# A convolution stage between two pointwise layers: loads before shift copies, an early PSUM move, taps under the gate, partial sums on GpSimd, and variance sums by token

### What does this kernel compute?

```python
def layer_norm(x, g, b):
    mu = jnp.mean(xf, axis=-1, keepdims=True)
    xc = xf - mu
    var = jnp.mean(xc * xc, axis=-1, keepdims=True)
    y = xc * lax.rsqrt(var + LN_EPS) * g + b

def conformer_conv(x, w_pw1, b_pw1, w_dw, b_dw, ln_g, ln_b, w_pw2, b_pw2):
    h = x @ w_pw1 + b_pw1
    a, gate = jnp.split(h, 2, axis=-1)
    h = a * jax.nn.sigmoid(gate)
    h = lax.conv_general_dilated(h, w_dw[:, None, :], window_strides=(1,),
        padding=[(CONV_WIDTH - 1, 0)], feature_group_count=D_MODEL, ...) + b_dw   # 31 taps, depthwise
    h = jax.nn.silu(layer_norm(h, ln_g, ln_b))
    return h @ w_pw2 + b_pw2
```

### What does the change do?

The sync engine issues the loads of pw2's first two chunks before it waits for the third convolved tile's gate. ScalarE moves the first convolved tile before the last sigmoid. VectorE does three taps between scaling and gating (in all steps but the first), multiplies before it makes `w_lo`, and has done ten taps a step in place of nine; in the last step three more taps stand ahead of `w_lo`. GpSimd adds six of the eight tiles of `conv_out` into one, so the mean takes three products in place of eight, all after the last taps. The variance sums are made by token (one column each, `conv_out`'s squares as the stationary operand), so root and reciprocal work on 128x4, and four products with the identity spread the result over a PSUM bank again, which the scaling reads.

```diff
-TAPS_A_CHUNK = 9
+TAPS_A_CHUNK = 10
+TAPS_UNDER_GATE = 3
...
+    ln_root_t = small[:, 32:36]
+    ln_inv_t = small[:, 10:14]
...
+    conv_total = tmp[:, 5, :]
...
         for m, j in enumerate(CONV_ON_PE):
+            if m == 2:
+                stream("pw2", w_pw2, 0, 1)
             sp.wait_ge(conv_gated, m + 1)
...
-            if m == 2:
-                stream("pw2", w_pw2, 0, 1)
         stream("pw2", w_pw2, 1)
...
+                pool.wait_ge(conv_moved, 1)
+                pool.wait_ge(conv_summed, 1)
+                nc.gpsimd.tensor_tensor(conv_total, conv_out[:, CONV_ON_PE[0], :], conv_out[:, CONV_ON_DVE[0], :],
+                                        ALU.add).then_inc(conv_total_made, 1)
+                added = 1
+                for on_pe, j in ((True, 1), (False, 1), (True, 2), (True, 3)):
+                    pool.wait_ge(conv_moved if on_pe else conv_summed, j + 1)
+                    pool.wait_ge(conv_total_made, added)
+                    part = conv_out[:, (CONV_ON_PE if on_pe else CONV_ON_DVE)[j], :]
+                    nc.gpsimd.tensor_tensor(conv_total, conv_total, part, ALU.add).then_inc(conv_total_made, 1)
+                    added += 1
...
-        layer("pw1", gate_in_place("pw1", ACT.Sigmoid, "b_pw1"), norm=True)
+        def conv_move(m):
+            act.wait_ge(conv_done, m + 1)
+            nc.scalar.activation(conv_out[:, CONV_ON_PE[m], :], ps[:, 4 + m % 2, :], ACT.Identity,
+                                 bias=col("b_dw", CONV_ON_PE[m])).then_inc(conv_moved, 1)
+
+        def pw1_finish(i, s, gate=gate_in_place("pw1", ACT.Sigmoid, "b_pw1")):
+            if isinstance(i, int) and i == KD // 2 - 1 and s:
+                conv_move(0)
+            gate(i, s)
+
+        layer("pw1", pw1_finish, norm=True)
         high_part("pw2", 0, 1)
-        for m, j in enumerate(CONV_ON_PE):
-            act.wait_ge(conv_done, m + 1)
-            nc.scalar.activation(conv_out[:, j, :], ps[:, 4 + m % 2, :], ACT.Identity, bias=col("b_dw", j))\
-                .then_inc(conv_moved, 1)
+        for m in range(1, len(CONV_ON_PE)):
+            conv_move(m)
...
-        nc.scalar.activation(rms_b[:, :], ps[:, 6, :], ACT.Sqrt, scale=1.0 / D_MODEL, bias=eps_ln)\
+        nc.scalar.activation(ln_root_t, ps[:, 6, 0:ST], ACT.Sqrt, scale=1.0 / D_MODEL, bias=eps_ln)\
             .then_inc(ln_root, 1)
...
         for c in range(KD):
             gate(c)
+            if c:
+                taken = taps_until(taken + TAPS_UNDER_GATE)
+            gated(c)
+            if c + 1 == KD:
+                taken = taps_until(taken + TAPS_UNDER_GATE)
             if c + 2 < KD:
                 low(name, c + 2)
             else:
                 low("pw2", c + 2 - KD)
-            gated(c)
-            until = TAPS_A_CHUNK * (c + 1) if c + 1 < KD else n_taps
-            for n in range(taken, until):
-                tap_of(CONV_ON_DVE[n // CONV_WIDTH], n % CONV_WIDTH)
-            taken = until
+            taken = taps_until(TAPS_A_CHUNK * (c + 1) if c + 1 < KD else n_taps)
...
         dve.wait_ge(ln_root, 1)
-        then(nc.vector.reciprocal(rms_b[:, :], rms_b[:, :]))
+        nc.vector.reciprocal(ln_inv_t, ln_root_t).then_inc(ln_inv, 1)
         dve.wait_ge(centred, KD)
+        dve.wait_ge(ln_rows, 1)
         for j in range(KD):
-            nc.vector.tensor_tensor(conv_out[:, j, :], conv_out[:, j, :], rms_b[:, :], ALU.mult)\
+            nc.vector.tensor_tensor(conv_out[:, j, :], conv_out[:, j, :], ps[:, 5, :], ALU.mult)\
                 .then_inc(ln_scaled, 1)
...
         for m in range(1, len(CONV_ON_PE)):
             tile_taps(m)
-            add_to_mean(CONV_ON_PE[m - 1], start=m == 1)
-            if m >= 2:
-                add_to_mean(CONV_ON_DVE[m - 2])
-        add_to_mean(CONV_ON_PE[-1], stop=True).then_inc(mean_rows, 1)
+        pe.wait_ge(conv_total_made, len(CONV_ON_PE) + len(CONV_ON_DVE) - 3)
+        nc.tensor.matmul(ps[:, 7, :], ones[:, :], conv_total, start=True, stop=False)
+        pe.wait_ge(conv_summed, len(CONV_ON_DVE))
+        nc.tensor.matmul(ps[:, 7, :], ones[:, :], conv_out[:, CONV_ON_DVE[-1], :], start=False, stop=False)
+        pe.wait_ge(conv_moved, len(CONV_ON_PE))
+        nc.tensor.matmul(ps[:, 7, :], ones[:, :], conv_out[:, CONV_ON_PE[-1], :], start=False, stop=True)\
+            .then_inc(mean_rows, 1)
 
         for j in range(KD):
             pe.wait_ge(squares_ready, KD * norm_no["ln"] + j + 1)
-            nc.tensor.matmul(ps[:, 6, :], ones[:, :], tmp[:, 4 + j % 2, :], start=j == 0, stop=j == KD - 1)\
-                .then_inc(ln_sums, 1)
+            for c in range(ST):
+                ins = nc.tensor.matmul(ps[:, 6, c:c + 1], tmp[:, 4 + j % 2, P * c:P * (c + 1)], ones[:, 0:1],
+                                       start=j + c == 0, stop=j == KD - 1, skip_group_check=True)
+            ins.then_inc(ln_sums, 1)
+        pe.wait_ge(ln_inv, 1)
+        rows_of(ln_inv_t, 5, ln_rows)
         out_layer("pw2", "up1", (ln_y_hi, ln_y_lo))
```

More of the change, by code:

```diff
@@ L320, in build @@
     ln_root = semaphore("ln_root")
+    ln_inv = semaphore("ln_inv")
+    ln_rows = semaphore("ln_rows")
+    conv_total_made = semaphore("conv_total_made")
     ln_hi = semaphore("ln_hi")
@@ L1224, in _, with taps_until @@
         taken = 0
+        def taps_until(until):
+            for n in range(taken, until):
+                tap_of(CONV_ON_DVE[n // CONV_WIDTH], n % CONV_WIDTH)
+            return until
         for c in range(KD):
             gate(c)
+            if c:
[3 more added lines that the diff above has]
+                taken = taps_until(taken + TAPS_UNDER_GATE)
             if c + 2 < KD:
```

### What does the profiler show before the change?

How to read it: one execution, slowest core, us unless ns; L and a number is a source line. 1 busy time by engine, 2 the same in 40 slices (tenths; PEclk the granted TensorE clock), 3 DMA queues, 4 the chain that set the end, 5 groups by cost and what they waited for, 6 DMA issues and landing times.

```text
span 2682.8 us, 30280 instructions
## 1 busy us (share of the span) xinstructions
PE 2547.7 (95%) x11680; PEld 2006.8 (75%) x11680; DVE 1054.3 (39%) x1579; ACT 710.5 (26%) x912; POOL 996.0 (37%) x322
## 2 busy tenths in 40 slices
PE   7998999989999999889999999999999889999998
PEld 5766787667788888547888877788887656788886
DVE  4473714647422315765223210422311365523311
ACT  2333223322222222132222222222222353222221
POOL 3321243212444343004443444344443564444442
PEclk9999999989999999999999999999999898999999
DMA  4221122202222232412222233322224001222222
GB/s 144 100 79 63 63 97 100 79 28 75 94 94 94 87 102 94 118 57 82 94 98 90 87 117 114 122 94 94 80 96 168 32 1 48 80 102 101 79 95 77
DMA packets 42033, 235.83 MB, mean 88 GB/s; under 512 B 5344, under 2 KB 5344, under 8 KB 21472
## 3 DMA queue, kind: packets, MB, share of 16 engines
q1 hardware_dynamic: 41808, 232.60, 25.2%
q10 hardware_dynamic: 144, 2.10, 0.2%
HBM read 222.86 MB, written 6.29 MB: 85 GB/s over the span
## 4 chain that ended last, share of the span: by engine, by line
PE 80%; issue 9%; DVE 7%; ACT 2%; POOL 2%; SPq 0%; DMA 0%; DVEq 0%; ACTq 0%; POOLq 0%
PE ps L1327 24%; PE ps L1329 24%; PE ps L1328 24%; PE ps L1675 2%; POOL w_lo L481 1%; PE ps L1600 1%; PE ps L1686 1%; DVE sq_sum L851 1%; PE ps L1661 1%; ACT w_hi L579 1%; DVE conv_out L1215 1%; DVE tmp L1215 1%; PE ps L1533 1%; PE ps L1512 0%; PE ps L1521 0%
## 5 line engine op out<-in xcount | busy, mean ns | idle before, releaser
L481 POOL TENSOR_TENSOR w_lo<-raw,w_hi 128x2048 fp32r<-128x2048 f32 (+1 forms) x212 | 901.0, 4250 | 1587.5 <-ACT w_hi L579 1587.5
L1327 PE MATMUL ps<-x_hi,w_hi 128*128 128x512 f32 x2048 | 810.9, 396 | 37.9 <-DVE x_lo L843 22.0
L1329 PE MATMUL ps<-x_hi,w_lo 128*128 128x512 f32 x2048 | 800.6, 391 | 0.0
L1328 PE MATMUL ps<-x_lo,w_hi 128*128 128x512 f32 x2048 | 800.2, 391 | 0.0
L1327 PEld LDWEIGHTS ps<-x_hi,w_hi 128*128 128x128 f32 x2048 | 386.4, 189 | 133.0 <-issue 29.4
L579 ACT ACTIVATE w_hi<-raw 128x2048 fp32r<-128x2048 f32 (+1 forms) x220 | 385.4, 1752 | 378.9 <-PE ps L1329 363.7
L1329 PEld LDWEIGHTS ps<-x_hi,w_lo 128*128 128x128 f32 x2048 | 386.2, 189 | 81.6
L1328 PEld LDWEIGHTS ps<-x_lo,w_hi 128*128 128x128 f32 x2048 | 386.8, 189 | 77.3
L953 DVE TENSOR_TENSOR tmp<-ps,rms_b 128x512 f32<-128x512 f32 x88 | 60.9, 692 | 596.6 <-PE ps L1329 580.5
L1327 PE MATMUL ps<-hid_hi,w_hi 128*128 128x512 f32 x704 | 278.1, 395 | 0.0
L1329 PE MATMUL ps<-hid_hi,w_lo 128*128 128x512 f32 x704 | 278.1, 395 | 0.0
(11 more groups left out here) (192 smaller groups left out, 2475.4 us busy)
## 6 DMA issues: line engine op xcount, KB each, us to landing
raw<-in_w_up SPq DMA_DIRECT2D x88, 1024.0 KB, 4.9
raw<-in_w_down SPq DMA_DIRECT2D x64, 704.0 KB, 4.1
raw<-in_w_feat SPq DMA_DIRECT2D x24, 1024.0 KB, 4.9
raw<-in_w_pw SPq DMA_DIRECT2D x12, 1024.0 KB, 5.1
raw<-in_w_tok SPq DMA_DIRECT2D x8, 1024.0 KB, 4.9
raw<-in_w_out SPq DMA_DIRECT2D x8, 1024.0 KB, 5.0
shifted<-conv_in SPq DMA_DIRECT2D x80, 67.5 KB, 2.0
bias<-in_bias_t SPq DMA_DIRECT2D x8, 512.0 KB, 6.0
```

The costliest lines, as they stand in the source:

```text
L481: nc.gpsimd.tensor_tensor(w_lo[:, s, 0:w], raw[:, s, 0:w], w_hi[:, s, 0:w].bitcast(f32), ALU.subtract).then_inc(lo_ready, 1)
L1327: nc.tensor.matmul(out, hi, src_hi, start=start, stop=False, skip_group_check=True)
L1328: nc.tensor.matmul(out, hi, src_lo, start=False, stop=False, skip_group_check=True)
L1329: return nc.tensor.matmul(out, lo, src_hi, start=False, stop=stop, skip_group_check=True)
```

### How fast was the old version?

| | us |
|---|---|
| median of 3 runs (lowest, highest) | 2685.44 (2681.49, 2686.8) |
| profiled execution, its own time | 2684.59 |
| its span | 2682.8 |
| TensorE busy | 2547.7 (95%) |
| VectorE busy | 1054.3 (39%) |
| ScalarE busy | 710.5 (26%) |
| GpSimd busy | 996.0 (37%) |
| mean granted TensorE clock, share of full | 0.978 |
| the convolution stage, from 1025 to 1200 us: TensorE busy | 155.44 of 175 |
| TensorE busy from 1025 to 1110 us | 84.99 of 85 |
| one tile's taps on TensorE at full clock, from 1088.38 us | 7.07 |
| ScalarE's idle time before rounding pw2's first chunk, ended by its load | 8.88 |
| VectorE's gate steps begin at | 1082.73, 1094.95, 1107.17, 1128.80 |

### What happened to the run time?

The edit hardly moved the run time (-0.35%).

| | before | after | ratio, 95% interval |
|---|---|---|---|
| first comparison, median | 2683.32 us (2679.09 to 2686.8, 6 runs) | 2673.24 us (2670.8 to 2676.48, 6 runs) | 0.9965 [0.9954, 0.9976] |
| the same two kernels again | 2686.27 us (2685.28 to 2688.51, 7 runs) | 2672.14 us (2670.46 to 2673.64, 4 runs) | 0.9948 [0.9932, 0.9965] |

The profiled execution after took 2672.23 us by its own time, with a span of 2670.4.

What follows compares the result with a forecast made beforehand. TensorE was taken as busy without a break to the last pw1 chunk's end, with the path to the end running through it from there. 16 + 1.3 - 0.7 - 3.5 = 13 us gained gave 2672 us, range 2666 to 2678.

Steps and rivals of the forecast that it cites:

- The main cause: TensorE from the end of the last pw1 chunk through the mean: waiting, clock and mean's passes together save 16 us.
- the mean's products: In the mean on TensorE: of 16 recorded passes six of about 0.48 us stay, 2.9 us, 5.9 us less.
- what takes the wait away: ScalarE moves the first tile before the last gate, so TensorE's wait for it goes: 8.20 us.
- the taps under the gate: Vector work under the gate cannot shorten the part to the last pw1 chunk; vector taps end near 1138 us, in time.
- The variance by token: In the norm: root and reciprocal net 1 to 2 us less; single-column sums 8.4 against 7.70, falling clock 4 us more.
- The strongest way to the other side: Loads delay the third tile's copies, GpSimd slows vector taps, ending 16 us late: 2686 us; within 0.2% 0.05, slower 0.02.

### Why was the prediction right, and where it was not?

The forecast was 2672 us and 13 us gained. The kernel took 2673.24 and in the second comparison 2672.14 us, 10 and 14 us less than before, and 14.6 us were gained by the time that pw2 starts. The total was right and so were most of its terms, but two attributions were incomplete, and some 6 us more that the kernel would take less with its old norm were not foreseen. As the whole time also moves by several microseconds with a stage that the change does not touch, a hit within 2 us of the median is in part luck; the gain within the convolution stage, 14.6 us against 13, is the better test.

- **The main cause.** TensorE's 8.20 us of waiting for the first convolved tile are gone, and with them the low clock that made the next tile's taps take 9.05 in place of 7.07. From the end of the last pw1 chunk to the end of the mean TensorE took 30.45 us where it took 46.93. These 16.5 us, forecast as 16, are 8.2 of waiting, 2.0 of the clock, 5.8 of the mean's products (8.7 us on TensorE's line, now 2.8), and 0.5 because the tap tiles follow one another. With the loads moved ahead alone, and nothing else changed, 11.2 us of the 14.6 were there.
- **A step that was half right: what takes the wait away.** The forecast credited the early move by ScalarE alone, though it named the late load as the root. With the loads ahead alone the wait went without that move, because the last sigmoid came early enough for the move behind it to start at 1123.34 us, before TensorE asked at 1124.75. With the early move alone the wait went too, but the late load still held the gates, new waits of 0.23, 2.42 and 0.73 us appeared, and only 7.4 us were gained. The loads were the better half, and the two do not add up.
- **A second one: the taps under the gate given no share.** The forecast was right that they shorten nothing up to the last pw1 chunk, and it had VectorE's taps done in time, near 1138 us, without a term for what makes them so. They ended at 1143.45, as GpSimd's adds slowed them, and still in time. With the loads ahead and GpSimd's sums, but the old gate loop, TensorE waited 4.83 us for VectorE's last tile, and pw2 began 2.3 us later than with the loads alone. The mean's 5.8 us, forecast as 5.9, depended on VectorE being 8.7 us earlier in the kernel after. By the rows most of that is the new gate loop, 4.6 of it the seven further taps done before its last step; its parts and the early move were not run apart in this.
- **The variance by token.** Forecast as a net loss of 3 us: 4.2 more in the sums (8.4 at full clock and 3.5 for the clock, against 7.70), 1.3 less behind them. Measured: 3.3 more (11.01 against 7.70) and 1.4 less (2.75 us in place of 4.14 from the last sum to the first scaling). The clock fell to half within them, as forecast from the last norm of the program, and by an estimate from the 0.94 us of a sum at the full clock it cost the 3.5 forecast. The 0.9 too many lie in the price of a single-column sum at full clock, taken as 1.05 where they follow one another at 0.94. With the old norm put back into the kernel after, pw2 began 1.9 us earlier.
- **What was not foreseen.** With the old norm put back the whole kernel took 2663.92 us where the kernel after took 2672.14 beside it, 8 less and not 2. Some 6 of these are in the stage of the stick-breaking attention about 900 us later, which no kernel here alters, 128.7 us long in place of 134.3 under another pattern of granted clock. With one needless product of 0.86 us in the mean it was 134.5 again, in one execution. What ties its length to the shift is open. Between before and after this hardly shows, since before had 133.6 there: 0.7 us. It is why gains of a part and of the whole kernel do not agree here: the loads ahead alone gained 11.2 us by pw2 and 7.6 in the median, with 137.4 us in the attention stage.
- **The strongest way to the other side** was vector taps and copies that end 16 us late. GpSimd did slow five vector instructions by about 1 us each, about the 5 us by which the taps missed their forecast, and the last sum still ended 3 us before it was wanted. The issue of the last copy began at 1133.6 us and the median copy landed 2.1 us later, so the copies were there near 1136, forecast near 1134, and ahead of the last tile's taps at about 1138.7.

### What carries over to other kernels?

When an engine waits for a move on another one, look at what that other engine waited for just before: here it was a load queued behind copies, and mending either was enough for the wait, but only mending the load kept the rest on time. Work taken off the critical engine pays only if the next engine in line is ready as early; fill that one's own waits first. Replacing wide products by single-column ones saves columns but can lose the clock, as here, and then loses time; here it would have gained next to nothing even at the full clock.

Judge a change of a few microseconds by the stage that it acts in, counted from a common event, and the whole time separately: a stage full of short waits elsewhere may answer to a small shift by several microseconds, as one did here.

### What did the hardware show that was not expected?

- The attention stage took 128.7, 133.6, 134.3 to 134.6, or 137.2 to 137.4 us in nine programs in which its instructions are the same, and repeated to 0.1 us in the two programs that were profiled twice, though it began 1.9 us apart in one of them. With a delay of 0.86 us some 900 us ahead of it, it took 134.5 in place of 128.7 (one execution). The granted clock's pattern goes with it; how the two are tied was not settled.
- TensorE was busy in its records from 1150.00 to 1161.01 us with single-column products, and its clock still fell to half (1.00 until 1152 us, 0.80 between 1152 and 1154, then 0.50), and a single-column sum of one tile then took 1.71 us in place of 0.94.
- GpSimd's adds of 128x512 lengthened a concurrent tap of VectorE from 0.74 to 1.77 us. But the last of these adds took 3.27 us while VectorE's taps beside it kept their 0.74: who is held varies.
